# First down projection by seven products, with weight sums made in device memory

**Trace summary.** How to read it: one execution, slowest core, us unless ns; L and a number is a source line. 1 busy time by engine, 2 the same in 40 slices (tenths; PEclk the granted TensorE clock), 3 DMA queues, 4 the chain that set the end, 5 groups by cost and what they waited for, 6 DMA issues and landing times.

```text
span 669.4 us, 12542 instructions; the slowest of 8 cores (667.5 to 669.4 us)
## 1 busy us (share of the span) xinstructions
PE 659.5 (99%) x4094; PEld 625.2 (93%) x4094; DVE 498.9 (75%) x698; ACT 343.8 (51%) x519; POOL 103.3 (15%) x94
## 2 busy tenths in 40 slices
PE   8999999999999999999999999999999999999996
PEld 8999999999999999999999999999889778788885
DVE  4899999798888887888633244782797746899895
ACT  5864433532343234364634334453682756887872
POOL 0203212312222232100101001341103001000000
PEclk9999999999999999999999999999999999999999
DMA  8423222222222322143556443443985459999990
GB/s 233 162 62 102 80 80 81 79 80 81 78 80 79 89 75 76 47 127 120 195 169 198 153 151 129 155 129 126 291 283 165 150 158 332 341 335 335 339 281 33
DMA packets 36127, 104.77 MB, mean 157 GB/s; under 512 B 4368, under 2 KB 4432, under 8 KB 35936
## 3 DMA queue, kind: packets, MB, share of 16 engines
q1 hardware_dynamic: 34720, 100.55, 46.7%
q10 hardware_dynamic: 752, 2.19, 1.1%
q0 software_dynamic: 592, 1.23, 0.6%
HBM read 103.07 MB, written 0.52 MB: 155 GB/s over the span
## 4 chain that ended last, share of the span: by engine, by line
PE 93%; DVE 2%; DMA 2%; issue 1%; ACT 1%; SPq 0%; DVEq 0%; POOL 0%; POOLq 0%; ACTq 0%
PE ps L1693 28%; PE ps L1695 28%; PE ps L1694 28%; PE ps L1900 2%; PE ps L1717 1%; PE ps L1906 1%; DMA raw<-weights_dram 1%; DMA plain_raw<-weights_dram 1%; DVE slot L1030 1%; PE ps L1723 1%; DVE yT L1280 1%; PE ps L2133 1%; PE ps L1859 0%; PE ps L1858 0%; PE ps L2017 0%
## 5 line engine op out<-in xcount | busy, mean ns | idle before, releaser
L1030 DVE TENSOR_TENSOR slot<-raw,slot 128x1024 fp32r<-128x1024 f32 (+1 forms) x138 | 163.5, 1225 | 85.6 <-ACT slot L624 85.3
L1693 PE MATMUL ps<-x_ops,op 128*128 128x344 f32 x564 | 180.6, 320 | 0.0
L1694 PE MATMUL ps<-x_ops,op 128*128 128x344 f32 x564 | 180.5, 320 | 0.0
L1695 PE MATMUL ps<-x_ops,op 128*128 128x344 f32 x564 | 180.4, 320 | 0.0
L624 ACT ACTIVATE slot<-raw 128x1024 fp32r<-128x1024 f32 (+1 forms) x138 | 140.8, 1049 | 36.4 <-DMA raw<-weights_dram 24.5
L1693 PE MATMUL ps<-h,slot 128*128 128x344 f32 x336 | 107.7, 321 | 0.3
L1695 PE MATMUL ps<-h,slot 128*128 128x344 f32 x336 | 107.4, 320 | 0.0
L1694 PE MATMUL ps<-h,slot 128*128 128x344 f32 x336 | 107.3, 319 | 0.0
L1693 PEld LDWEIGHTS ps<-x_ops,op 128*128 128x128 f32 x564 | 106.0, 188 | 0.0
L1695 PEld LDWEIGHTS ps<-x_ops,op 128*128 128x128 f32 x564 | 105.9, 188 | 0.0
L1694 PEld LDWEIGHTS ps<-x_ops,op 128*128 128x128 f32 x564 | 105.8, 188 | 0.0
(11 more groups left out here) (236 smaller groups left out, 919.3 us busy)
## 6 DMA issues: line engine op xcount, KB each, us to landing
raw<-weights_dram SPq DMA_DIRECT2D x133, 512.0 KB, 8.9
op_raw<-weights_dram SPq DMA_DIRECT2D x80, 256.0 KB, 2.6
x_raw<-xT_dram SPq DMA_DIRECT2D x8, 344.0 KB, 8.3
x1T<-xT_dram SPq DMA_DIRECT2D x8, 344.0 KB, 4.8
raw<-weights_dram SPq DMA_DIRECT2D x4, 384.0 KB, 18.9
plain_raw<-weights_dram SPq DMA_DIRECT2D x4, 256.0 KB, 7.0
band<-band_dram ACTq DMA_DIRECT2D x1, 1024.0 KB, 5.7
plain_raw<-weights_dram SPq DMA_DIRECT2D x1, 512.0 KB, 12.4
```

The lines of the kernel that those rows point to most:

```text
L1030: dve.tensor_tensor(filled(u, unit(u, 1)), filled(u, raw(u)), filled(u, unit(u, 0)).bitcast(F32), ALU.subtract)\
L1693: pe.matmul(acc, s[0], m[0], start=first, stop=False)
L1694: pe.matmul(acc, s[0], m[1], start=False, stop=False)
L1695: return pe.matmul(acc, s[1], m[0], start=False, stop=last)
```

**Starting point.**

| what | before |
|---|---|
| two runs | 670.46, 707.36 us |
| profiled execution: time, span of its slowest core | 671.16 us, 669.4 us |
| spans of the 8 cores | 667.5 to 669.4 us |
| mean granted TensorE clock | 0.997 to 0.999 |
| busy: PE, PEld, DVE, ACT, POOL | 99%, 93%, 75%, 51%, 15% |
| chain that ended last: PE, DVE, DMA | 93%, 2%, 2% |
| DMA | 104.77 MB, mean 157 GB/s |

**Task.**

```python
def rmsnorm(x, g):
    xf = x.astype(jnp.float32)
    y = xf * lax.rsqrt(jnp.mean(xf * xf, axis=-1, keepdims=True) + RMS_EPS)
    return (y * g.astype(jnp.float32)).astype(x.dtype)

def swiglu(h, w_gate, w_up, w_down):
    return (jax.nn.silu(h @ w_gate) * (h @ w_up)) @ w_down

# x: (1, 1024, 1024) f32; D_MODEL = 1024, D_FF = 2752
    x = x + 0.5 * rmsnorm(swiglu(rmsnorm(x, g_ffn1_pre), w1_gate, w1_up, w1_down), g_ffn1_post)
    h = rmsnorm(x, g_mix_pre)
    z = h @ w_in                     # pool channels, q, k, v
    ...                              # pooling mixer, dilated window attention, w_out
    x = x + 0.5 * rmsnorm(swiglu(rmsnorm(x, g_ffn2_pre), w2_gate, w2_up, w2_down), g_ffn2_post)
```

**Modification.** The hidden state's 22 inner tiles and 8 output tiles of the down projection are cut into two halves each, and the tokens into their two halves, so that the product is one of 2x2 blocks (A: weights, B: hidden state). It is computed by seven products of 4 output tiles x 11 inner tiles, each with three matmuls per tile product. Five of them take a sum or difference of two weight blocks, five a sum or difference of two blocks of the hidden state (VectorE, beside the product before). Four of the weight sums are made in device memory while gate and up run: SyncE copies one block there (4 transfers per pair), GpSimd issues transfers that accumulate the other onto it. The fifth, for the third product, is loaded as two blocks and subtracted on GpSimd. ScalarE copies three of the products from PSUM into x1T with its sign, VectorE adds the four others to it; some products go on in the PSUM banks of the one before. The tokens' x is reloaded by halves into the place of y, the last inner tile is filled up with zeros, and the norm chain of the first half, which ran beside the second half of y, runs beside the last two products.

```diff
+KT2 = FT // 2          # 11
+Q = DT // 2            # 4
+PER_PRODUCT = -(-Q * KT2 // 8)    # 6 units of up to 8 weight tiles
+NDOWN = 7
+U_MID = GU1 + NDOWN * PER_PRODUCT
+DOWN_W = (("A21", "A22"), ("A22",), ("A11", "A22"), ("A11", "A12"), ("A12", "A22"), ("A11",), ("A11", "A21"))
+STAGED = 2
+ADDED = tuple(p for p in range(NDOWN) if len(DOWN_W[p]) == 2 and p != STAGED)      # 0, 3, 4, 6
+DOWN_H = ((("B11",), 1), (("B21", "B11"), -1), (("B11", "B22"), 1), (("B22",), -1), (("B21", "B22"), 1), (("B22", "B12"), -1),
+          (("B12", "B11"), 1))
+W_RUNS, W_ADDS_FROM = 4, 7
+DOWN_COPIES, DOWN_SUMS = (0, 2, 3), (1, 4, 5, 6)
...
+        w_added = nc.dram_tensor("w_added", (len(ADDED) * PER_PRODUCT, P, D), F32, kind="Internal").ap()
...
SyncE, gate and up:
                 for j in range(1, JT):
                     load_pair(j)
+                    if j > PAIR0:
+                        copy_w(W_RUNS)
+                def copy_w(n):
+                    for _ in range(min(n, len(w_copies))):
+                        p, to, src = w_copies.pop(0)
+                        sp.dma_start(to, src).then_inc(copied_w[p], 16)
GpSimd, gate and up:
                     block_sums(nc.gpsimd, j, SUM_ORDER)
+                    if j >= W_ADDS_FROM:
+                        add_w(W_RUNS)
+                add_w(len(w_adds))
+                def add_w(n):
+                    for _ in range(min(n, len(w_adds))):
+                        p, to, src = w_adds.pop(0)
+                        pool.wait_ge(copied_w[p], 16 * len(runs_of(p, 0)))
+                        pool.dma_start(to, src, accum_op=ALU.add, max_dma_last_dim=4 * D).then_inc(added_w[p], 16)
SyncE, down:
+                        if p in ADDED:
+                            sp.wait_ge(added_w[p], 16 * len(runs_of(p, 1)))
+                            sp.dma_start(filled(u, raw(u)), filled(u, added_at(u))).then_inc(raw_in[RAW_CELL[u]], 16)
+                        else:
+                            for cols, src in runs_at(DOWN_W[p][0], u):
+                                sp.dma_start(raw(u)[:, cols], src).then_inc(raw_in[RAW_CELL[u]], 16)
+                for u in range(GU1, U_MID):
+                    p, k = down_at(u)
+                    if p < STAGED and k >= PER_PRODUCT - 3 and p == STAGED - 1:
+                        load_staged(u + 3)
+                    if p == STAGED and k < 3:
+                        load_staged(u + 3)
+                    if p != STAGED:
+                        load(u)
+                def load_staged(u):
+                    for e in (0, 1):
+                        n = STAGE_NO[u, e]
+                        if n < NSTAGE:
+                            sp.wait_ge(used, GU1)
+                        else:
+                            w_summed(sp, GU1 + STAGED * PER_PRODUCT + (n - NSTAGE) // 2)
+                        for cols, src in runs_at(DOWN_W[STAGED][e], u):
+                            sp.dma_start(stage(u, e)[:, cols], src).then_inc(stage_in[n % NSTAGE], 16)
GpSimd, down:
+                def staged_sum(u):
+                    for e in (0, 1):
+                        pool.wait_ge(stage_in[STAGE_NO[u, e] % NSTAGE], 16 * STAGE_COUNT[u, e])
+                    pool.wait_ge(used, RAW_AFTER[u] + 1)
+                    a, b = (filled(u, stage(u, e)) for e in (0, 1))
+                    pool.tensor_tensor(filled(u, raw(u)), a, b, ALU.subtract).then_inc(w_sum, 1)
+                for u in range(GU1, U_MID):
+                    p, k = down_at(u)
+                    if is_staged(u + 3):
+                        staged_sum(u + 3)
...
+                    for n in CHAIN0.get(u, ()):
+                        if n:
+                            x_squares((n,))
VectorE, down:
                     for u in range(GU1, U_MID):
-                        if u > GU1:
-                            lo(u + 2)
-                        if 0 <= u - GU1 - 3 < len(H_CHUNKS):
-                            h_lo(1, u - GU1 - 3)
+                        for at, q in ((2, 0), (3, 1), (5, 2)):
+                            if k == at:
+                                sums_of(p, q)
...
+                        if p + 1 < NDOWN:
+                            if len(DOWN_H[p + 1][0]) == 2:
+                                for c in {0: (0, 1), 1: (2,)}.get(k, ()):
+                                    form_sum(p + 1, c)
+                            for c in {2: (0,), 3: (1,), 4: (2,)}.get(k, ()):
+                                form_lo(p + 1, c)
...
+                        for n in CHAIN0.get(u, ()):
+                            chain(0, (n,))
+                        if u == GU1:
+                            lo(GU1 + 2)
+                        if u + 3 <= U_MID + 1:
+                            lo(u + 3)
TensorE:
-                    for y in range(2 * DT):
-                        hf = y // DT
-                        for f in range(FT):
+                    for p in range(NDOWN):
+                        adds, more = p in DOWN_ADDS_ON, p + 1 in DOWN_ADDS_ON
+                        for q in range(Q):
...
+                            for i in range(KT2):
+                                t = q * KT2 + i
+                                u = GU1 + p * PER_PRODUCT + t // 8
...
+                                w = [blocks(u, part, P)[:, t % 8, :] for part in (0, 1)]
+                                x = [form_at(p)[:, part if p < NDOWN - 1 else 1 - part, i, :] for part in (0, 1)]
+                                mm = product(of_down(p, q), w, x, i == 0 and not adds, i == KT2 - 1, adds or more)
```

More of the change, by code:

```diff
@@ L88, in stream_at, with down_at, is_staged, down_cols @@
 def stream_at(u):
-    return u if u < U_DOWN[1] else u - DOWN1
+    return u if u < U_MID else u - U_MID + GU1 + DOWN1
+DOWN_W = (("A21", "A22"), ("A22",), ("A11", "A22"), ("A11", "A12"), ("A12", "A22"), ("A11",), ("A11", "A21"))
[4 more added lines that the diff above has]
+W_RUNS, W_ADDS_FROM = 4, 7
+F_CHUNKS = ((0, 4), (4, 8), (8, KT2))
+DOWN_BANK = (0, 4, 0, 4, 4, 0, 0)
+DOWN_ADDS_ON = (2, 4, 6)
+DOWN_COPIES, DOWN_SUMS = (0, 2, 3), (1, 4, 5, 6)
+def down_at(u):
+    return divmod(u - GU1, PER_PRODUCT)
+def is_staged(u):
+    return GU1 + STAGED * PER_PRODUCT <= u < GU1 + (STAGED + 1) * PER_PRODUCT
+def down_cols(u):
+    return slice(0, P * min(8, Q * KT2 - 8 * down_at(u)[1]))
+def down_runs(u, block):
+    row, col = int(block[1]) - 1, int(block[2]) - 1
+    t0, runs = 8 * down_at(u)[1], []
+    for t in range(t0, min(t0 + 8, Q * KT2)):
+        n = FT * (2 * (t // KT2) + row) + KT2 * col + t % KT2
+        if runs and n % 8 and t % KT2:
+            runs[-1][2] += 1
+        else:
+            runs.append([t - t0, n, 1])
+    return runs
+NSTAGE = 5
+STAGE_NO = {(_u, _e): 2 * (_u - GU1 - STAGED * PER_PRODUCT) + _e for _u in range(GU1, U_MID) if is_staged(_u) for _e in (0, 1)}
+STAGE_COUNT = {(_u, _e): sum(len(down_runs(v, DOWN_W[STAGED][e])) for (v, e), _m in STAGE_NO.items() if _m <= _n and _m % NSTAGE == _n % NSTAGE)
+               for (_u, _e), _n in STAGE_NO.items()}
+F_SUM_COUNT = {}
+for _p in range(NDOWN):
+    for _c in range(len(F_CHUNKS)):
+        if len(DOWN_H[_p][0]) == 2:
+            F_SUM_COUNT[_p, _c] = len(F_SUM_COUNT) + 1
+CHAIN0 = {GU1 + 5 * PER_PRODUCT + 3: (0,), GU1 + 5 * PER_PRODUCT + 4: (1,), GU1 + 5 * PER_PRODUCT + 5: (2,), GU1 + 6 * PER_PRODUCT: (3, 4),
+          GU1 + 6 * PER_PRODUCT + 1: (5,), GU1 + 6 * PER_PRODUCT + 2: (6,), GU1 + 6 * PER_PRODUCT + 3: (7,)}
+ACC_COUNT = {(1, q): q + 1 for q in range(Q)} | {"C11": Q + 1} | {(p, q): Q + 2 + Q * (p - 4) + q for p in (4, 5, 6) for q in range(Q)}
+COPY_COUNT = {(p, q): Q * n + q + 1 for n, p in enumerate(DOWN_COPIES) for q in range(Q)}
 RING1, RING2, RING3 = 4, 9, 12
@@ L122, with loads_of @@
 RAW_CELLS = sorted(set(RAW_CELL.values()))
+def loads_of(u):
+    if u == U_END - 1:
+        return 2
+    if not GU1 <= u < U_MID:
+        return 1
+    p = down_at(u)[0]
+    return 0 if p == STAGED else 1 if p in ADDED else len(down_runs(u, DOWN_W[p][0]))
+RAW_COUNT = {_u: sum(loads_of(v) for v in range(_u + 1) if RAW_CELL.get(v) == RAW_CELL[_u]) for _u in RAW_CELL}
 SPLIT_COUNT = {_u: sum(1 for v in range(_u + 1) if v in RAW_CELL) for _u in range(U_END)}
@@ L258, in layer_program @@
         x1T = over(0, "x1T", [P, DT, TOK])
-        yT = over(4 * DT * TOK, "yT", [P, DT, TOK])
+        x_half = [over(4 * DT * TOK + 4 * DT * TH * n, f"x_half{n}", [P, DT, TH]) for n in (0, 1)]
+        stages = [over(4 * DT * TOK + 4 * D * n, f"stage{n}", [P, D]) for n in range(NSTAGE)]
+        assert 4 * NSTAGE * D <= 4 * DT * TOK
         at = 0
@@ L592, in _ @@
                     load_pair(j)
-                for u in range(GU1, U_END):
+                    if j > PAIR0:
[8 more added lines that the diff above has]
+                        load(u)
+                    n = u - GU1 - (STAGED + 1) * PER_PRODUCT - 1
+                    if 0 <= n < DT:
+                        if n == 0:
+                            w_summed(sp, GU1 + (STAGED + 1) * PER_PRODUCT - 1)
```

(134 more changed lines are left out.)

243 lines of the change are left out of this document (135 added, 108 removed).

**Outcome.** Slower: a run takes 8.4% more time than it did.

The kernel takes 727.41 us (median of 11 runs, 722.29 to 730.36) against 670.83 us before (median of 10): 1.084 times as long, 95% interval 1.0804 to 1.0877. It is slower by 57 us where 13 us less were forecast. The profiled execution took 722.29 us, the span of its slowest core is 720.6 us (712.6 to 720.6 over the cores), and the mean granted TensorE clock fell from between 0.997 and 0.999 to between 0.956 and 0.967. In some executions a few cores are granted a lower clock, whatever the kernel; where the experiments show such cores beside others, only those at a mean clock of 0.97 and more are compared.

What follows compares the result with a forecast made beforehand. TensorE was taken as the bound where the change acts. From 670.5 us, 18.1 were saved and 2.5 (VectorE), 2.5 (staged sums) and 1 (transfers) added: 658 us, between 650 and 680.

Steps and rivals of the forecast that it cites:

- 924 matmuls instead of 1040 save 18.1 us: Down projection: seven products need 924 matmuls; the 116 dropped, at 0.156 us each, save 18.1 us on the chain ending last.
- The transfers take 41 us of all DMA engines for copying: Gate and up: copying 12.6 MB needs 41 us, accumulating 82 more, of about 270; later operand loads cost 1 us in all.
- Accumulating costs double: Gate and up: accumulating 12.6 MB was priced at double the queue's rate of 16 MB in 26% of 200 us, 82 us.
- The strongest other side: Gate and up: held-up operand loads make VectorE feed TensorE late, 1.5 us in each of 18 pairs, 685 us; slower: chance 0.16.
- The staged sums cost 2 to 3 us: Down projection: second product's last loads wait behind GpSimd's first weight sum for the third, about 7 us late; charged 2 to 3.
- VectorE's full order in the last two products costs 2 to 3 us: Down projection's end: with the first half's norm chain, VectorE's work wants about 44 us in 41, losing 2 to 3 us.

**Why the prediction was wrong.**

**Main cause of the outcome: the weight sums in device memory cost 45 of the 57 us, and they cost it in gate and up, not in the stage that was changed.** Their copying and accumulating transfers filled the DMA engines beside the operand loads. With the copying and accumulating transfers left out the kernel took 682.2 us instead of 727.4, and gate and up ended at 301 us instead of 341. In the change TensorE waited 30.5 us there for operands whose loads took 12.1 us to land instead of 2.5, and after the long waits it ran at half its clock for a while.

- *924 matmuls instead of 1040 save 18.1 us.* The count was right. The saving does not show in the time: with the transfers and the staged sums (the third product's weight sums, which GpSimd makes) both left out, the kernel took 672.2 us, as before the change. Where its TensorE did not wait, from 320 to 400 us, it started 129 matmuls in each 20 us, as in the kernel before; the waits of the down projection and the clock behind them eat what the missing matmuls give.
- *The transfers take 41 us of all DMA engines for copying and, at double the price, 82 for accumulating, in 270 us, so they cost 1 us.* This is the step that failed, in three ways. The price: the forecast put the rate of the weight loads, 52 us of one engine for each MB, on transfers from device memory to device memory in short rows. The run with copies alone showed 91, the one with accumulations alone 134. These prices rise with the load: beside the copies, in the change itself, the accumulations held the engines 167 us for each MB. Whether the engines or the device memory behind them made the packets slow was not measured apart. The average: copies and accumulations run together from 108 to 234 us, not spread over 270. One pair of gate and up lasts 84 matmuls x 0.157 = 13.2 us; of the 12.6 MB in 52 copies and in 54 accumulations, four copies (0.242 MB each) want 88, four accumulations (0.233 MB) 125 and the pair's own loads (1.05 MB) 57 us of one engine, together 270, that is 16.9 us of all 16. They ask for more than there is. Copies and loads alone want 9.1 us, and that kernel lost nothing; accumulations and loads want 11.4, and it lost some 15 us. And the queueing: an engine need not be full for a load to wait behind others. The Trainium skill, "DMA: Bandwidth & Descriptors", section "Queues, rings and completion order", has each DMA engine take turns between the queues that it has work for; the trace is in line with it, since the operand loads slowed (5.8 us) when only GpSimd's queue had been added.
- *Accumulating costs double.* Against copying it cost 1.5 times as much, 134 against 91 us of one engine for each MB; the larger error was in what it was double of. The Trainium skill, "Collectives: The Full Stack", section "The bandwidth ceiling: the fold count and why AG ≠ RS ≠ AR", says that the reducing transfer of a collective gives two read descriptors for each piece where a copy gives one. The trace agrees in the direction: at the same 1.4 KB a packet, the accumulations cost the 134 and the copies the 91. GpSimd's own time for issuing (54 times 1.15 us) is not the main cause: with the accumulations alone it was the same, and the kernel lost some 15 us. With a plain second transfer in place of the accumulating one, gate and up ended at 308 to 316 us instead of 331 to 341; its 54 issues took 0.52 us each.
- *The strongest other side: late loads in every pair, 685 us.* The mechanism was the one that came, the size was far off: 1.5 us in each of 18 pairs were assumed; the loss was 40 us, mostly between 120 and 260 us, with 30.4 us of it in seven waits of up to 10.2 us. It should have had far more weight than a chance of 0.16.
- *The staged sums cost 2 to 3 us.* The place was right: in the change the first sum (376.7 to 379.4 us) stands on the chain that ends last, then the load that was held up behind it (4.5 us). The size was not: in the kernel without the transfers, leaving out the sums too took the time from 682.2 to 672.2 us, 10 us. The trace of the change shows TensorE waiting 3.7 us from 383 to 404 us and 2.0 us from 404 to 426 us and, from 380 to 400 us, 82 matmuls at a granted clock of 0.83 where 129 fit.
- *VectorE's full order in the last two products costs 2 to 3 us.* Mis-sized, and the first wait was another: in the change TensorE waits 9.6 us for GpSimd's sums of squares at two groups of column sums, which stand in its order where the squares aren't ready. In the kernel without transfers and staged sums these waits were 8.6 us; with them left out too, the down projection was about 2 us shorter by the medians (6 on one core), and 4.7 us came back as a wait for VectorE before the projections. VectorE was indeed behind, as forecast: in the change from 488 to 510 us ScalarE's squares, which GpSimd adds up, waited 8.3 us for its additions.
- *The clock.* The sum had no term for it. Behind a wait of 7 us in gate and up the matmuls stood 0.29 instead of 0.157 us apart. Not every wait did this: from 340 to 360 us, with a wait of 3.0 us, the granted clock stayed at 1.00. With transfers and staged sums left out, the down projection took 166.3 us on the slowest core: 924 matmuls at 0.156 us are 144, the waits 12; the other 10 go with the stretches of lower clock (0.83 to 0.95) and the small matmuls of the norms. How that rest divides was not measured apart. The Trainium skill, "TensorE: Matmul & The Clock Gate", section "HAM oscillation — how this bites in real kernels", tells of the same: gaps between matmul bursts bring the half clock back; the trace agrees, with 82 starts from 380 to 400 us at a granted clock of 0.83.

**What to carry to other kernels.**

Price DMA work in time of the engines, from rows of the same kind of transfer, and add it up over the stretch in which the transfers really overlap, not over the stage: here 16.9 us were asked of 13.2. A queue that is 26% busy is not free if the loads on it must land in time; beside copies that brought the DMA share to 0.6 to 0.7 the kernel lost nothing, at about 0.8 with accumulations some 15 us, at 0.9 to 1.0 with both about 40. Prefer copies to accumulations, which cost 1.5 times as much for each MB. In a stage that keeps TensorE full without slack, charge each new wait, and for a long one also a stretch at half clock behind it.

**What was not expected of the hardware.**

- Copying in device memory took 91 us of one DMA engine for each MB, loading into SBUF 54, accumulating 134 (167 beside the copies): rates that hold for these rows of 512 B to 4 KB.
- Two streams that cost 0 and about 15 us when each ran alone cost about 40 us together.
- For the same rows GpSimd's accumulating transfers and SyncE's copies came out in packets of 1.4 KB, GpSimd's plain transfers, without `max_dma_last_dim`, in 3.3 KB; the plain ones cost about the same for each MB at either size (91 and 95 us).
- After a wait of 7 us TensorE's first matmul took 0.63 us and the next ones stood 0.29 us apart (1.2 GHz), before it went back to 0.157 (2.4 GHz).
